# Interleaving crossed and straight quadrant products in a chunked RWKV-7 recurrence, with a level block crossed by ScalarE

### What does this kernel compute?

```python
def rwkv_prepare(m, w0, w2_decay, a0, a2_iclr, g2_gate, k_k, k_a):
    ...
    w_log = w0 + jnp.einsum('btdr,drc->btdc', jnp.tanh(wd), w2_decay)
    w = jnp.exp(-jnp.exp(-jax.nn.softplus(-w_log) - 0.5))
    a = jax.nn.sigmoid(a0 + jnp.einsum('btdr,drc->btdc', ad, a2_iclr))
    ...
def wkv_bidir(r, k_d, v, kk, w, a, state0):
    ...
    def step(s, inp):
        r_t, w_t, k_t, v_t, aa_t, bb_t = inp
        sa = jnp.einsum('dbhij,dbhj->dbhi', s, aa_t)
        s = s * w_t[..., None, :] + sa[..., :, None] * bb_t[..., None, :] + v_t[..., :, None] * k_t[..., None, :]
        y_t = jnp.einsum('dbhij,dbhj->dbhi', s, r_t)
        return s, y_t
```

### What does the change do?

Six things are changed. (1) The first products of level 0 (Z) are interleaved, one for one, with the "known" products that were issued after them; those of level 1 with half of the within-chunk products of the visit before, in the latent part; and those of level 2 with the state products of the visit before's second step, whose output products now come ahead of them. (2) The second set of block products (L1921), which gave the block on the other row half, is left out. ScalarE copies that block from one row half to the other instead, from the PSUM banks 0 and 1 into MbT, unmasked; the level masks now include the triangle. (3) VectorE's mask of that block is left out, and the products with KT, which overwrite the two banks, wait for the copies. (4) The decay product takes its operands from the other row half than the rate product, and both are cut into two column halves, in turn. (5) To that end ScalarE's tanh of the decay inputs is two instructions that write across row halves, and the weights are loaded by two transfers into swapped halves. (6) GpSimd's level masks wait for the copies of (2).

```diff
@@ decay_pe @@
-            pe.matmul(ps[:, b0, :], pT[dl, 12, c0:c0 + P], w2d[dl, :], start=True, stop=True).then_inc(*up("wl"))
-            pe.matmul(ps[:, b1, :], pT[dl, 13, c0:c0 + P], a2i[dl, :], start=True, stop=True).then_inc(*up("al"))
+            for n in range(2):
+                cut = slice(n * RW // 2, (n + 1) * RW // 2)
+                w_ = pe.matmul(ps[:, b0, cut], pT[CHUNKS[1 - dr], 14 + sec, tl * P:(tl + 1) * P], w2d[CHUNKS[1 - dr], cut], start=True, stop=True)
+                a_ = pe.matmul(ps[:, b1, cut], pT[CHUNKS[dr], 13, c0:c0 + P], a2i[CHUNKS[dr], cut], start=True, stop=True)
+            w_.then_inc(*up("wl"))
+            a_.then_inc(*up("al"))
@@ products_pe @@
-                        pe.matmul(ps[CHUNKS[1 - c], 2 + b, (HP + q) * HN:(HP + q + 1) * HN], BT[hb, q, CHUNKS[c]], ar[hb, 0, q, CHUNKS[c]],
-                                  start=True, stop=True)
@@ products_end_pe @@
             pe.wait_ge(*at("near", v + 1))
+            pe.wait_ge(*at("Mb", 2 * v + 2))
             with_rows(pe, v, KT).then_inc(*up("Mk_mm"))
@@ known_pe becomes known_one, one product of it; level_z_pe @@
+        def level_z_pe(pe, v, l, beside=None, last=None):
...
+                        if (q, c) == (HP - 1, 1):
+                            ins.then_inc(*up("Z_mm"))
+                        if beside:
+                            ins = beside(s_, q, g, c, rows_) or ins
+            if last:
+                ins.then_inc(*up(last))
+
+        def known_level_pe(pe, v):
+            pe.wait_ge(*at("Mk", v + 1))
+            level_z_pe(pe, v, 0, lambda s_, q, b, c, rows_: known_one(pe, v, q, b, rows_), "X_mm")
@@ within_pe @@
+        def within_corrected(pe, v, s_, q, b, rows_):
+            o = slice((HP + q) * HN, (HP + q + 1) * HN)
+            return pe.matmul(ps[rows_, b, o], MbT[v % 2][rows_, 1, s_, :], WU[rows_, s_, HN:2 * HN], start=(q == 0), stop=False, skip_group_check=True)
+
+        def within_level_pe(pe, v, l):
+            pe.wait_ge(*at("Q_mm", v - 3))
+            level_z_pe(pe, v + 1, l, lambda s_, q, b, c, rows_: within_corrected(pe, v, s_, q, b, rows_))
@@ step_pe @@
+        def step_state_one(pe, v, i, q, b):
+            dr = VISITS[v][1]
+            c, hb, o = i if dr == 0 else 1 - i, slice(b * HN, (b + 1) * HN), slice((HP + q) * HN, (HP + q + 1) * HN)
+            return pe.matmul(ps[hb, 2 + c, o], FTs[hb, HP * c + q, :], state[hb, dr, q, :], start=False, stop=True, skip_group_check=True)
+
+        def step_level_pe(pe, v, i, l):
+            pe.wait_ge(*at("S", 2 * v + i))
+            pe.wait_ge(*at("F", 2 * v + i + 1))
+            level_z_pe(pe, v + 1, l, lambda s_, q, g, c, rows_: step_state_one(pe, v, i, 2 * g + q // 2, c) if q % 2 else None, "S_mm")
@@ rwkv_pe, the order of visit v @@
-                    level_z_pe(pe, v, 0)
-                    known_pe(pe, v)
+                    known_level_pe(pe, v)
...
-                if this:
+                if this and out_:
+                    within_level_pe(pe, v - 1, 1)
+                elif this:
                     level_z_pe(pe, v, 1)
...
                 if before:
                     step_pe(pe, v - 1, 0)
...
-                if this:
+                if out_:
+                    step_pe(pe, v - 1, 1, False)
+                if this and before:
+                    step_level_pe(pe, v - 1, 1, 2)
+                elif this:
                     level_z_pe(pe, v, 2)
-                if before:
-                    step_pe(pe, v - 1, 1)
@@ ScalarE; crossed_act comes ahead of solve_act @@
+        def crossed_act(a, v):
+            a.wait_ge(*at("near", v + 1))
+            for c in range(2):
+                a.activation(MbT[v % 2][CHUNKS[1 - c], 0, :, :].rearrange("p (b q) n -> p b q n", b=2),
+                             ps[CHUNKS[c], 0:2, 0:HP * HN].rearrange("p b (q n) -> p b q n", n=HN), ACT.Copy).then_inc(*up("Mb"))
@@ masks_dve @@
             d.wait_ge(*at("Ti_mm", v + 1))
-            both_banks(0, 2, HP * HN).then_inc(*up("Mb"))
-            inner(0, 2, f"first{dr}").then_inc(*up("T0"))
+            inner(0, 2, f"near{1 - dr}").then_inc(*up("T0"))
```

More of the change, by code:

```diff
@@ L199, in shape_constants @@
         cols[f"pair{d}"] = np.concatenate([before, before | (ic == jc)], 1)
-        after = (ic > jc) if d == 0 else (ic < jc)
-        cols[f"first{d}"] = after & ((ic // 2) == (jc // 2))
         cols[f"near{d}"] = before & ((ic // 2) == (jc // 2))
-    for b in (2, 4, 8, 16, 32):
-        cols[f"lev{b}"] = ((ic // (2 * b)) == (jc // (2 * b))) & ((ic // b) != (jc // b))
+        for b in (2, 4, 8, 16, 32):
+            cols[f"lev{d}_{b}"] = before & ((ic // (2 * b)) == (jc // (2 * b))) & ((ic // b) != (jc // b))
     cols["chunks"] = -DECAY / 2 * ((r // CH) == np.arange(2)[None, :])
@@ L283 @@
     "act_1": (("cs", 2), ("sp_exp", 1), ("qk_out0", 12), ("v_out0", 4), ("att_exp", 8), ("gate_out", 10), ("lru_gate", 16),
-              ("lru_tanh", 8), ("lru_square", 8), ("lru_sqrt", 1), ("gate_out2", 14), ("hT2_ctx", 8), ("hT2_act", 12), ("p_read", 20), ("lora", 2), ("xcs", 8), ("spec", 4),
+              ("lru_tanh", 8), ("lru_square", 8), ("lru_sqrt", 1), ("gate_out2", 14), ("hT2_ctx", 8), ("hT2_act", 12), ("p_read", 20), ("lora", 3), ("xcs", 8), ("spec", 4),
               ("fno", 4), ("catT", 2), ("h2T1", 8), ("fold_pairs", 1), ("h2T0", 4), ("ek", 2), ("mask4", 1)),
@@ L1406, in load2_pool @@
             ffn_wait(p, "ffn_pe", "f2", FC - 1, "P3")
-            get(w2d, x["w2_decay_2"][0].rearrange("d r c -> (d r) c"))
+            for c in range(2):
+                get(w2d[CHUNKS[1 - c], :], x["w2_decay_2"][0][c])
             get(a2i, x["a2_iclr_2"][0].rearrange("d r c -> (d r) c"))
@@ L1417, in load2_pool @@
             get(ln0b, x["ln0_b_2"].partition_broadcast(P), "ln0_in")
-        IN2_CONST = 10 * 16
+        IN2_CONST = 11 * 16
         def ada_dve(d, i, m, work):
@@ L1661, in in2_shift_act @@
             a.wait_ge(*at("ctx_shift", 10))
-            a.activation(pT[:, 12, :], pT[:, 12, :], ACT.Tanh).then_inc(*up("lora"))
+            for c in range(2):
+                a.activation(pT[CHUNKS[1 - c], 14:16, 0:S], pT[CHUNKS[c], 12, :].rearrange("p (a n) -> p a n", n=S), ACT.Tanh).then_inc(*up("lora"))
             a.activation(pT[:, 14:16, S:2 * S], pT[:, 14:16, S:2 * S], ACT.Tanh, scale=0.5).then_inc(*up("lora"))
@@ L1862, in decay_pe @@
             c0 = sec * S + tl * P
-            dl = slice(dr * HN, (dr + 1) * HN)
             b0, b1 = decay_banks(v)
@@ L1932, in products_end_pe, with known_one @@
             pe.wait_ge(*at("near", v + 1))
+            pe.wait_ge(*at("Mb", 2 * v + 2))
             with_rows(pe, v, KT).then_inc(*up("Mk_mm"))
-        def known_pe(pe, v):
+        def known_one(pe, v, q, b, rows_):
             sec, _, tl = VISITS[v]
[L1938 to L1944, removed]
+            return pe.matmul(ps[rows_, 2, head(q, b)], MkT[v % 2][rows_, 0, HP * b + q, :], tokv(sec, tl, 2)[rows_, head(q, b)],
+                             start=True, stop=True)
         def changed(v, l, a):
@@ L1964, in build @@
         HC = HN // 2
-        def level_z_pe(pe, v, l):
+        def level_z_pe(pe, v, l, beside=None, last=None):
             n = NL * v + l
@@ L1980, in level_z_pe @@
                                         start=True, stop=True)
-                ins.then_inc(*up("Z_mm"))
+                        if (q, c) == (HP - 1, 1):
[7 more added lines that the diff above has]
+            level_z_pe(pe, v, 0, lambda s_, q, b, c, rows_: known_one(pe, v, q, b, rows_), "X_mm")
         def level_t_pe(pe, v, l):
@@ L2038, in queries_pe @@
             ins.then_inc(*up("Q_mm"))
-        def within_pe(pe, v):
+        def within_corrected(pe, v, s_, q, b, rows_):
[4 more added lines that the diff above has]
+            level_z_pe(pe, v + 1, l, lambda s_, q, b, c, rows_: within_corrected(pe, v, s_, q, b, rows_))
@@ L2041, in within_pe @@
+        def within_pe(pe, v, alone):
             sec, _, tl = VISITS[v]
-            V, mb, mk = tokv(sec, tl, 2), MbT[v % 2], MkT[v % 2]
+            V = tokv(sec, tl, 2)
             pe.wait_ge(*at("Q_mm", v - 3))
[L2044 to L2049, removed]
@@ L2050, in within_pe @@
-            ins.then_inc(*up("yl_mm"))
-        def step_pe(pe, v, i):
+            for b in range(2):
+                for q in range(HP):
+                    s_, o = HP * b + q, slice((HP + q) * HN, (HP + q + 1) * HN)
+                    if alone:
+                        for rows_ in CHUNKS:
+                            within_corrected(pe, v, s_, q, b, rows_)
+                    for rows_ in CHUNKS:
+                        ins = pe.matmul(ps[rows_, b, o], MkT[v % 2][rows_, 1, s_, :], V[rows_, head(q, b)], start=False, stop=False, skip_group_check=True)
@@ L2054, in step_pe @@
+        def step_pe(pe, v, i, states=True):
             dr = VISITS[v][1]
@@ L2069, in step_pe @@
                     ins.then_inc(*up("y"))
[L2070 to L2073, removed]
```

(16 more changed lines are left out.)

### What does the profiler show before the change?

One profiled execution on the slowest core, in us unless ns is written; L12 is line 12 of the kernel. 1 busy time (PEld: TensorE's weight loads), 2 busy tenths in 40 slices (PEclk: granted clock), 3 DMA queues, 4 the chain that ended last, 5 costly groups with the idle time before them and its releaser, 6 DMA issues.

```text
span 2188.1 us, 34383 instructions
## 1 busy us (share of the span) xinstructions
PE 2113.2 (97%) x15065; PEld 1284.7 (59%) x15066; DVE 828.7 (38%) x1390; ACT 386.3 (18%) x818; POOL 91.4 (4%) x106
## 2 busy tenths in 40 slices
PE   8999999999999999999988999999999999999997
PEld 6667786888677766677776533434344344344432
DVE  2666682622244344266676411211112211111113
ACT  1001200240111122254442110110001000000000
POOL 1000000000000011112211000000000000000000
PEclk9999999999999999999999899999999999999999
DMA  8697776244544461000013799999999999999996
GB/s 300 214 323 237 269 255 206 87 141 157 177 140 150 140 228 50 3 3 4 23 33 124 307 425 425 426 427 424 425 426 427 424 425 419 422 422 426 426 426 266
DMA packets 153910, 581.64 MB, mean 266 GB/s; under 512 B 9588, under 2 KB 108732, under 8 KB 120736
## 3 DMA queue, kind: packets, MB, share of 16 engines
q1 hardware_dynamic: 149776, 564.70, 65.5%
q0 software_dynamic: 3568, 12.72, 1.7%
q10 hardware_dynamic: 416, 2.01, 0.3%
HBM read 578.32 MB, written 3.43 MB: 266 GB/s over the span
## 4 chain that ended last, share of the span: by engine, by line
PE 90%; DVE 4%; DMA 3%; ACT 1%; issue 1%; SPq 0%; DVEq 0%
PE ps L2913 23%; PE ps L737 11%; PE ps L2921 10%; PE ps L928 8%; PE ps L805 7%; PE ps L1621 4%; PE ps L2892 3%; PE ps L2954 3%; PE ps L1064 2%; PE ps L1036 2%; PE ps L1979 1%; PE ps L2081 1%; DMA arena<-in_w 1%; PE ps L1238 1%; DMA ring<-in_ffn_w_down 1%
## 5 line engine op out<-in xcount | busy, mean ns | idle before, releaser
L2913 PE MATMUL ps<-ring,const 128*64 128x512 f32 (+1 forms) x1536 | 473.8, 595 | 0.0
L2913 PEld LDWEIGHTS ps<-ring,const 128*64 128x64 f32 (+1 forms) x1536 | 160.6, 144 | 305.0 <-issue 304.7
L2913 PE MATMUL ps<-arena,const 128*64 128x512 f32 (+1 forms) x512 | 225.7, 593 | 0.0
L3152 DVE TENSOR_SCALAR arena<-ps 128x1024 f32<-128x1024 f32 x18 | 22.0, 1224 | 469.5 <-PE ps L2913 469.5
L2921 PE MATMUL ps<-ring,const 128*64 128x512 f32 (+1 forms) x768 | 190.6, 594 | 1.7 <-DMA ring<-in_w 1.7
L737 PE MATMUL ps<-ring,arena 128*128 128x256 f32 x800 | 186.4, 384 | 4.4 <-DMA ring<-in_ffn_w_down 3.0
L928 PE MATMUL ps<-arena,ring 128*128 128x256 f32 x800 | 173.1, 379 | 0.0
L737 PEld LDWEIGHTS ps<-ring,arena 128*128 128x128 f32 x800 | 151.9, 193 | 26.8 <-issue 4.1
L928 PEld LDWEIGHTS ps<-arena,ring 128*128 128x128 f32 x800 | 151.9, 190 | 20.7
L805 PE MATMUL ps<-ring,arena 128*128 128x512 f32 x352 | 154.7, 592 | 0.0
L2921 PEld LDWEIGHTS ps<-ring,const 128*64 128x64 f32 (+1 forms) x768 | 65.7, 143 | 113.3 <-issue 111.8
(11 more groups left out here) (524 smaller groups left out, 2495.8 us busy)
## 6 DMA issues: line engine op xcount, KB each, us to landing
ring<-in_w SPq DMA_DIRECT2D x96, 2048.0 KB, 19.5
ring<-in_w SPq DMA_DIRECT2D x96, 1024.0 KB, 17.2
arena<-in_w SPq DMA_DIRECT2D x32, 2048.0 KB, 20.0
ring<-in_w_in SPq DMA_DIRECT2D x26, 1536.0 KB, 7.4
arena<-in_w SPq DMA_DIRECT2D x32, 1024.0 KB, 19.2
ring<-in_w_ada SPq DMA_DIRECT2D x16, 1536.0 KB, 9.1
ring<-in_ffn_w_gate SPq DMA_DIRECT2D x44, 512.0 KB, 5.2
ring<-in_ffn_w_up SPq DMA_DIRECT2D x44, 512.0 KB, 6.3
```

Source lines behind the costliest of these rows:

```text
L2913: ins = pe.matmul(ps[a * n:(a + 1) * n, q, :], xsT[:, k, a * n:(a + 1) * n], chunk(chunks[a])[:, q * 512:(q + 1) * 512], start=False, stop ...
```

### What were the times without the change?

| | |
|---|---|
| median of 3 runs | 2199.12 us (2197.51 to 2200.36) |
| the profiled execution | 2190.25 us, its span 2188.1 us |
| mean granted TensorE clock | 0.994 |
| TensorE matmul, busy | 2113.2 us (97%) |
| VectorE, busy | 828.7 us (38%) |
| ScalarE, busy | 386.3 us (18%) |
| GpSimd, busy | 91.4 us (4%) |
| chain that ended last | PE 90%, DVE 4%, DMA 3%, ACT 1%, issue 1% |

### Faster or slower?

The kernel needs nearly the same time, 0.45% more.

The changed kernel takes 2207.32 us (median of 5 runs, 2204.54 to 2209.31) against 2197.51 us (5 runs, 2193.71 to 2200.36): the ratio is 1.0045, 95% interval [1.0032, 1.0058]. It is slower by about 10 us where a time 9 us shorter was forecast. Its profiled execution took 2204.54 us, with a span of 2202.6 us and a mean granted clock of 0.988 (before: 2190.25, 2188.1 and 0.994).

The account below looks back on a forecast made before the run. TensorE's products were taken to set the recurrence's pace (busy 211.6 of 235 us). Context 6.0, latent 3.2, within 2.7, state -1.4 and tanh -0.3 gave about 10 us, 9 kept: 2190 us, 2185 to 2196 in 8 of 10 cases.

Parts of the forecast that it names:

- The products would run as fast as the quadrants allow: Recurrence: mixing crossed and straight level products brings both to 16 ns each, hiding 32 records, about 0.9 us.
- Of 1.8 us saved ahead of level 0's second products, 1.0 would be had in each visit: Before the first level: waits for MkT's second mask and VectorE's sums leave 1.0 of 1.8 us saved per visit.
- The crossed copies would cost 0.7 us in each of four visits and nothing in the others: Products into L1921's banks wait for crossed copies: about 0.7 us in four latent visits, hidden in four context visits.
- The state products would lose 0.2 us per visit: State update: hides 16 records, 0.45 us, but exposes the state-copy wait, 0.38 us; counted as -0.2 in seven visits.
- The strongest way to the other side: Crossed, state and level copies each add about 1.2 us TensorE idle per visit; about 2204 us; slower given 0.05.

### Why was the prediction wrong?

The main cause: TensorE was busy for 90% of the recurrence, but the time of its products did not set the pace where the change made them shorter. The recurrence grew by 10.7 us in the profiled runs. TensorE's busy time fell by 5.8 us there and its idle time rose by 16.6: 11.9 us more of waits for ScalarE and VectorE, and 4.7 us more of waits for the next block of 256 of its own instructions. The clock fell with it: 21.5 us of the recurrence ran at 1.2 GHz instead of 3.4, and the median granted clock of the runs is 0.986 against 0.991. In 25 runs of the kernel before, a clock lower by 0.001 went with about 1.4 us more (0.992 and 2191.7 us for the fastest, 0.988 and 2202.7 for the slowest), and within the variants with 0.9 to 1.4. By that, 4.5 to 7 of the 10 us go with the lower clock; this is an estimate from a correlation.

One pair of kernels bears the cost of the clock out. Both have the interleaving and TensorE's block product, and one has ScalarE's crossed copies besides, with nobody reading that product. Their recurrences have the same idle time (31.4 and 31.2 us), yet the one with the copies takes 234.1 us instead of 227.9: all of the 6.2 us is TensorE's busy time, with 20.5 us instead of 9.6 at half clock.

Two comparisons divide the loss. With the crossing undone (TensorE makes the second block product again, ScalarE copies nothing across) and all else of the change kept, the kernel took 2193.73 us, ratio 0.9991 [0.9978, 1.0004]: the shortened products, for which some 9 of the 10 us were forecast, gave some 2 us and no gain clear of the noise. The crossing then took 12 us more, although alone on the kernel before it cost nothing (2200.11 against 2200.33 us).

- **The products would run as fast as the quadrants allow: right.** The 64 matmul records of level 0's first products and the known products start within 0.94 us instead of 1.69, 15 ns each instead of 27, which gives back 0.75 us where 0.9 was forecast. Decay and rate products side by side take 1.07 us to the next product instead of 1.05 + 0.86 (1.0 was forecast). The Trainium skill, TensorEngine Tiling (Array Packing), section Key Properties, says that different tiles can run weight loads and matmuls in parallel; the traces agree.
- **Of 1.8 us saved ahead of level 0's second products, 1.0 would be had in each visit: this step failed.** The end of that stretch is set by a chain that the change does not shorten: VectorE's masks of the KT products, its two sums, ScalarE's two tanh, then its copies of Z. It took 3.13 us before and 3.05 after. VectorE's sums were named as the limit, and ScalarE's tanh, which stand ahead of the copies in its program, were missed. Level 0's second products waited for those copies for 8.4 us in all, against 1.1 before: about 1.0 us more in each of seven visits, of 1.6 us saved there. With the two tanh moved behind the copies, and nothing else, the kernel took 2202.49 us (ratio 1.0023); with the known products serial again it took 2203.53 us (1.0028), faster than the changed kernel although TensorE had more to do.
- **The crossed copies would cost 0.7 us in each of four visits and nothing in the others: near in the four, wrong in the others, and wrong as a price.** The wait ahead of the KT products is 0.57 to 0.58 us in each of the four latent visits, but also 0.71 us in one context visit and 1.37 us in the first, ahead of the recurrence's first product. The same waits within the recurrence (3.0 us) stand in the kernel with the crossing alone, which lost nothing. So their price is not their length: beside shortened products the crossing cost 12 us.
- **The state products would lose 0.2 us per visit: not contradicted.** They do disappear behind level 2's products: 48 records start within about 0.93 us, as the 32 of level 2 alone did. With the old order restored the ratio was 1.0035 against 1.0045, within each other's intervals.
- **Not in the sum at all: TensorE's supply of instructions.** The gaps inside functions all stand at the same count modulo 256, and end 1.2 to 1.6 us after a packet of the instruction queue lands. They take 11.6 us of the recurrence before and 16.3 after. Their length follows no single part of the change: it is 12.6 us with the crossing undone and 16.0 us with the crossing alone, and neither kernel is slower than the one before. It can grow where waits are taken out: removing 7.9 us of waits from the kernel without crossing returned 9.5 us at block starts and no time. Putting the removed block product back with nobody reading it, and leaving every wait and copy in place, took the kernel to a ratio of 1.0019, with 4.3 us less at block starts and 4.1 us less of waits.
- **Nor was the clock.** At 1.2 GHz the merged products of level 0 took 1.67 us instead of 0.94; at that rate the 17.3 us more of busy time at half clock cost 7.6 us at most. In the changed kernel each of the six falls to 1.2 GHz begins within 1.7 us of the end of a gap of 1.37 to 2.43 us; the one at 994 us comes behind gaps of 1.22, 1.54 and 1.76 us within ten microseconds. Other gaps of 1.4 to 1.7 us were followed by none. The Trainium skill, TensorE: Matmul & The Clock Gate, section What's actually happening, says that activity releases the throttle; that fits the direction, and one filled variant bears it out too (half-clock time 7.9 instead of 21.5 us when TensorE got unread work). Another does not: with the unread block product alone it stayed at 20.5 us.

What stays open: why the crossing, which alone leaves the clock at 0.9905, goes with 0.9855 to 0.986 beside the interleaving, where the same kernel without it has 0.989. The two kernels with equal idle time and unequal clock show that the amount of idle time alone does not explain it. How much of the loss is a shift of block boundaries, particular to this layout of the program, is also open: boundaries were moved only by adding instructions, and a shift with no product added was not tried. The decay and rate products were never put back alone, so their share is not known. The parts of the recurrence are single profiled runs, and executions of one kernel differ by some us.

The strongest way to the other side named the right events, exposed copies and idle TensorE, and gave 2204 us; it was given a small chance. That its time comes near the measured one is partly luck: it has 1.2 us for each exposed copy in every visit, where 0.6 us ahead of the KT products and 1.0 us ahead of level 0's second products were measured, and it leaves out the clock and the supply of instructions.

### What carries over to other kernels?

Before shortening an engine's work in one stretch, follow the other engines' chains to the next point where it must meet them, in their program order, unrelated instructions ahead of the awaited one included: if a chain is as long as the work, the saving turns into a wait. Where small products come so fast that 256 instructions take less than the 3.2 us that lay between two packets at the least here, count TensorE's instructions as well as their time, and look whether gaps without a releaser stand at a fixed count modulo 256 and end a fixed time after a packet of the instruction queue. Take a change of several parts apart on the chip: here one part cost nothing alone and 12 us with the others.

### What did the runs show of the hardware?

- TensorE stalls where its next 256 instructions have not arrived: for up to 1.3 us in the kernel before, 1.8 us in the changed one and 3.4 us in the variant without crossing and with late tanh. All 152 such gaps of over 0.3 us in ten traces end 1.19 to 1.64 us after a packet of the instruction queue landed, and no packet followed the one before by less than 3.2 us in this stretch.
- 64 instructions per visit that nobody needs, placed ahead of a wait, made a kernel 0.26% faster (ratio 1.0019 [1.0008, 1.0030] against 1.0045 [1.0032, 1.0058]).
- Of two kernels with equal idle time in the recurrence, the one with 10.9 us more at half clock took 6.2 us longer there; 64 small matmul records took 1.67 us at 1.2 GHz and 0.94 us at 2.4.
- The time of one and the same kernel goes with the mean granted clock of its execution: about 1.4 us for 0.001 in 25 runs.
